# Casting the expert tables of an encoder layer: the same rows, copied in another order

**Profile.** The page is one execution under the profiler, slowest core; times in us unless marked ns, Lnnn a source line. Parts: engine busy times, 40 slices in busy tenths (PEclk is TensorE's granted clock), DMA queues, the critical chain, the costliest instruction groups (busy, mean ns, idle before and its releaser), DMA issues.

```text
span 3367.8 us, 51449 instructions; the slowest of 8 cores (3325.3 to 3367.8 us)
## 1 busy us (share of the span) xinstructions
PE 2872.1 (85%) x15665; PEld 1499.4 (45%) x15665; DVE 2170.6 (64%) x6477; ACT 1299.0 (39%) x2135; POOL 97.8 (3%) x183
## 2 busy tenths in 40 slices
PE   4979995665464639999999999999999999999998
PEld 2543334443353415455544455454555445444443
DVE  4644555559696957887768888875787664333334
ACT  2759994433342422222224432223442222431114
POOL 1000000000000000000000000000000000000000
PEclk7989998787676769999999999999999999999999
DMA  8758698445998996656666566666566566555551
GB/s 141 136 89 132 94 143 127 76 126 154 173 199 185 184 260 205 202 190 230 211 208 191 183 232 198 206 214 189 191 216 206 178 196 218 167 188 194 188 188 69
DMA packets 236010, 595.61 MB, mean 177 GB/s; under 512 B 14304, under 2 KB 159200, under 8 KB 212576
## 3 DMA queue, kind: packets, MB, share of 16 engines
q1 hardware_dynamic: 208816, 423.03, 39.8%
q0 software_dynamic: 26928, 169.29, 25.7%
HBM read 569.01 MB, written 175.18 MB: 221 GB/s over the span
## 4 chain that ended last, share of the span: by engine, by line
PE 55%; DMA 14%; DVE 13%; ACT 8%; issue 6%; another core or an unknown queue 3%; SPq 1%; DVEq 0%; POOL 0%; ACTq 0%; POOLq 0%
PE p_all L887 21%; PE p_all L878 20%; ACT s_arena L938 7%; DMA s_arena<-u 7%; DVE s_arena L1151 7%; PE p_all L860 5%; PE p_all L660 3%; DMA s_arena<-x 2%; DMA s_arena<-rden 2%; DMA s_arena<-w_ukv 1%; PE p_all L909 1%; PE p_all L775 1%; DMA gmat<-s_arena 1%; DMA rden<-s_arena 1%
## 5 line engine op out<-in xcount | busy, mean ns | idle before, releaser
L938 ACT ACTIVATE s_arena<-p_all 128x512 bf16<-128x512 f32 (+9 forms) x1728 | 1084.8, 731 | 1865.9 <-PE p_all L878 1308.4
L1151 DVE TENSOR_TENSOR s_arena<-s_arena 128x1024 bf16<-128x1024 bf16 (+9 forms) x1800 | 981.5, 578 | 625.3 <-ACT s_arena L938 517.5
L878 PE MATMUL p_all<-s_arena 128*128 128x512 bf16 x4096 | 976.7, 382 | 26.1 <-DMA s_arena<-u 25.9
L887 PE MATMUL p_all<-s_arena 128*128 128x512 bf16 x4096 | 967.7, 380 | 0.0
L878 PEld LDWEIGHTS p_all<-s_arena 128*128 128x128 bf16 x4096 | 401.0, 99 | 515.6 <-issue 50.6
L887 PEld LDWEIGHTS p_all<-s_arena 128*128 128x128 bf16 x4096 | 406.0, 99 | 439.9 <-issue 2.3
L1151 DVE TENSOR_TENSOR s_arena<-s_arena,p_all 128x512 f32<-128x512 f32 x544 | 369.8, 684 | 213.8 <-PE p_all L887 211.8
L860 PE MATMUL p_all<-s_arena 128*128 128x128 bf16 x2048 | 282.7, 295 | 121.8 <-DVE s_arena L1151 106.8
L860 PEld LDWEIGHTS p_all<-s_arena 128*128 128x128 bf16 x2048 | 225.9, 117 | 187.6 <-issue 148.9
L1250 DVE RECIPROCAL s_arena<-p_all 64x512 f32<-64x512 f32 x32 | 107.4, 3356 | 112.6 <-PE p_all L723 112.6
L712 PE MATMUL p_all<-s_arena 96*128 96x512 bf16 x512 | 154.8, 384 | 1.6 <-ACT s_arena L938 1.6
(11 more groups left out here) (107 smaller groups left out, 1522.9 us busy)
## 6 DMA issues: line engine op xcount, KB each, us to landing
s_arena<-u SPq DMA_DIRECT2D x256, 512.0 KB, 5.9
s_arena<-v SPq DMA_DIRECT2D x64, 2048.0 KB, 9.3
gmat<-s_arena POOLq DMA_DIRECT2D x64, 1024.0 KB, 6.6
s_arena<-gmat SPq DMA_DIRECT2D x64, 1024.0 KB, 12.0
u<-peer_u POOLq DMA_DIRECT2D x32, 1024.0 KB, 15.8
v<-peer_v POOLq DMA_DIRECT2D x32, 1024.0 KB, 25.3
s_arena<-x SPq DMA_DIRECT2D x32, 512.0 KB, 8.8
scores<-s_arena SPq DMA_DIRECT2D x16, 1024.0 KB, 13.4
```

The costliest lines, as they stand in the source:

```text
L878: ins = h.matmul(pt, lhsT=Ub[q % 3][:, k % 2, c * 128:(c + 1) * 128], rhs=XT[:, :, c, :], start=c == 0, stop=c == 7)
L887: ins = h.matmul(pt, lhsT=Wb[gc % 2][:, c, t * 128:(t + 1) * 128], rhs=Vb[gc % 2][:, c, cg * 512:(cg + 1) * 512], start=c == 0, stop=c == 7)
L938: return h.activation(out=out, in_=in_, func=func, **kw)
L1151: return h.tensor_tensor(out=out, in0=in0, in1=in1, op=op)
```

**Starting point.**

| what | before |
|---|---|
| time, median of 3 runs (lowest to highest) | 3363.07 us (3358.37 to 3402.44) |
| the profiled execution's own time | 3369.32 us |
| its span on the slowest core (all cores) | 3367.8 us (3325.3 to 3367.8) |
| TensorE, VectorE, ScalarE busy | 85%, 64%, 39% of the span |
| software DMA queue (q0) | 26,928 packets, 169.29 MB |
| first product of the dense PEER layer starts | 1253.13 us |

**Reference program.**

```python
def peer_ffn(xn, w_q, keys1, keys2, u_tab, v_tab):   # u_tab, v_tab: (16384, 1024) float32
    q = (xt @ w_q).reshape(T, PEER_HEADS, 2, PEER_HALF)
    s1 = jnp.einsum('thd,kd->thk', q[:, :, 0], keys1)
    s2 = jnp.einsum('thd,kd->thk', q[:, :, 1], keys2)
    # the 16 best pairs of keys per head: expert numbers eidx, softmax weights g
    ...
    def chunk(args):
        xc, ec, gc = args
        a = jax.nn.gelu(jnp.einsum('td,thkd->thk', xc, u_tab[ec]), approximate=False)
        return jnp.einsum('thk,thkd->td', gc * a, v_tab[ec])
```

**Change tried.** A cast still covers the same 512 rows of a table and ends in one semaphore increment. Both its sides are now described as 4 x 128 rows, so that after row 0 comes row 4, then row 8, and rows 1, 5, 9 follow later: no two rows that come after each other in the description are neighbours in memory. A row is 4 KB in float32 and 2 KB in bfloat16.

```diff
         def cast():
 
             dst, src, rs = next(casts)
-            h.dma_start(out=dst[rs, :], in_=src[rs, :]).then_inc(sig("uv16", 16).sem, 16)
+            h.dma_start(out=dst[rs, :].rearrange("(p b) n -> b p n", b=4), in_=src[rs, :].rearrange("(p b) n -> b p n", b=4)).then_inc(sig("uv16", 16).sem, 16)
```

**Forecast.** It took nearly full DMA engines, shared by casts, stores and loads, to bound the tile-by-tile stage. Waits cut by 35 to 50 us, less 10 to 20 us given back, made about 28 us less: 3335 us, range 3265 to 3415.

**Outcome.** Run time stayed within half a per cent, up by 0.5%.

The changed kernel took 3381.94 us (median of 6 runs, lowest 3374.48), the kernel before 3364.99 us (median of 6, lowest 3358.37). The ratio is 1.005, with a 95% interval of 1.0031 to 1.0069: a small loss, about 17 us, clear of noise. Some executions of either kernel ran at a lower clock on one or both dies; they are in the medians, but left out of all ratios. Two figures given for the kernel before are to be corrected: 8 casts belong to the projection and 25 to the tile-by-tile stage, not 10 and 23; and on the profiled core the first product of the dense layer starts at 1209.1 us, while 1253.13 us is where the chain of waits comes back to it after a load of `u`.

The account below looks back on a forecast made before the run.

Parts of the forecast that it names:

- the way to the other side: Tile-by-tile stage: casts on 4 of 16 engines hold up gmat stores and score loads, some 100 us; over 2% slower: 0.15.
- a third to a half would go, 35 to 50 us: Tile-by-tile stage: of 102.65 us of waits on h_mid stores and x loads, 35 to 50 us would go.
- The first half of the mechanism: Tile-by-tile stage: engines alternating between queues after each packet let small stores through sooner; SP queue waited 150.6 us on h_mid.
- the casts matter mainly in the tile-by-tile stage: Before the dense PEER layer, casts matter mainly from about 840 to 1200 us; VectorE stalls roughly a quarter of 340 us.
- 28 us of gain: Whole kernel: the waits saved, less what the packets and last casts give back, make about 28 us less, 3335 us.
- one packet a row, 32,768 in all: Software queue: one packet per row, 512 a cast, 32,768 in all, against 26,928 in the whole queue before.
- gave back 10 to 20 us: Tile-by-tile stage: extra packets on nearly full engines, and last casts gating the first load of u, cost 10 to 20 us.

**Why the prediction was wrong.**

**What the measured loss is.** The kernel became 17 us slower, 3381.94 us for 3364.99. The main cause is the outer dimension of 4: with it a cast runs on about 4 of the 16 DMA engines. A lone cast held a DMA share of 0.28 and moved 53 GB/s, where it had been 0.83 to 1.02 and 175 GB/s. The same rows described with an outer dimension of 16 took 0.9905 of the time before (0.988 to 0.993), the change as made 1.005, and packets as large as before on four engines 1.0242. The Trainium skill, page "DMA: Bandwidth & Descriptors", section "Why a DMA increments its semaphore by 16 and not by 1", states that a DMA takes the largest number of engines up to 16 that divides the slowest dimension of both sides; by that rule 4 x 128 rows get 4 engines and 16 x 32 get 16. The traces agree: a share of 0.28 of 16 engines is 4.5. The section has an exception for some copies of the software queue, which get 16 all the same; these casts were not among them.

**Where it is lost.** The prediction named four engines only as the way to the other side, with a price of 100 us in the tile-by-tile stage, and had no term for them in its sum. The loss lies in the dilated attention, which went from 224.3 to 256.2 us. GpSimd, which issues the casts, stands idle 48.6 us before the last cast of the full attention; the load of w_out that follows in program order is issued at 516.8 us, and VectorE waits 42.7 us for it. With that load put ahead of the last three casts the wait was 2.0 us and the stage 240.0 us; with the old form in the full attention alone the stage took 230.9 us. So 25 of the 32 us come with the 22 casts of the full attention, and about half of the 32 is the place of that load behind them; how the four engines cost the other half was not taken apart.

**The step that failed: of 102.65 us of waits on stores and loads in the tile-by-tile stage, "a third to a half would go, 35 to 50 us".** The first half of the mechanism was right: with packets of one row the SP queue no longer waited on stores to h_mid (150.6 us before, no row after), and the Trainium skill, the same page, section "Queues, rings and completion order", says that an engine goes round its queues packet by packet; this trace agrees. With packets as large as before on four engines the waits on h_mid stood at 169.6 us. But the 35 to 50 us came out as 0.6: the tile-by-tile stage took 470.8 us before and 470.2 us after, and 469.6 to 477.1 us in all seven kernels that kept every cast there, with small packets or large, on 4 engines or on 16. The waits moved to the other queue: ScalarE waited 125.2 us for stores to gmat, 12.8 before. With the 25 casts of this stage left out it took 414.8 us, at a DMA share of 0.41 for 0.86. So the casts cost this stage 56 us and their form costs it nothing; that it is the amount of transfer that it pays for is the likeliest reading, and no run moved less with the same number of casts. I had read waits on the chain as removable without asking what shared the engines with them. (The sum of 102.65 us also left out one load of x of 23.27 us on the same stretch of the chain.)

**A gain that was missed.** The prediction said that the casts matter mainly in the tile-by-tile stage. In the projection a load of x, issued just after three casts, took 36.08 us of the chain; with row packets it no longer did, and the full attention ended at 479.1 us in place of 498.2. The change made in the projection's 8 casts alone took 0.9952 of the time before (0.9918 to 0.9985).

**The sum.** 19 us won up to the end of the full attention, 32 lost in the dilated attention and 3 won in the other two stages make 10 us of loss in the mean of the cores, where 28 us of gain were forecast; the time of the slowest core, over several runs, is 17 us longer. The forecast of 3335 us was 47 us too low. The range, 3265 to 3415 us, held the time; the direction was wrong.

**The number of packets.** The prediction took one packet a row, 32,768 in all. The software queue got 129,024 more than before. The prediction gave back 10 to 20 us for its packets and for the last casts; neither shows in the stage where it was booked. But the held GpSimd is in part theirs: it was held at 2,048 packets a cast on four engines, and not ahead of w_out at 512 packets a cast on 16 engines, nor with large packets on four. Many packets on 16 engines were not tried.

**What to carry to other kernels.**

When a DMA's description is rearranged, look at its outermost dimension first: measure one that runs alone, its share and its GB/s, and make that dimension 16 if the order of the rows allows it. Small packets in a background queue took waits away from the other queue here, but where the engines were nearly full in either form they only handed them to whoever stood behind in their own; the gain here came where the engines were less full, in the projection. And a queue that issues background copies and a load that others need is only as quick as its slowest copy: put the needed load first.

**What the runs showed of the hardware.**

A cast on four engines came with three further packets of under 512 bytes for each packet of data. In the changed kernel the software queue has 129,024 packets more than before, of which the packets under 512 bytes are 98,304 (112,608 less 14,304), three for each of the 32,768 rows; they carry 0.39 MB (169.68 less 169.29), about 4 bytes each. With large packets on four engines there are 6,144 more (20,448 less 14,304), three for each of 2,048. With 16 engines there are none: 14,304 as before. Why was not tried. Three is also what comes out if each of the 12 engines without data gets as many small packets as each of the four with data, but no view shows which engine a packet ran on.

GpSimd's time for issuing a cast rose with the packets: 0.49 us before (32 packets a cast), 0.61 us with large packets on four engines (128), 0.63 us with row packets on 16 (512), 1.11 us with row packets on four (2,048). In the full attention of the changed kernel it was held after every seventh cast, 14,336 packets. Its instructions in that stage (start us, us, what, idle time before and what ended it):

```profile
312.05 1.11 POOL L577 DMA_DIRECT2D u<-peer_u  x1 [9.88 <-PE p_all L723]
336.51 2.21 POOL L577 DMA_DIRECT2D u<-peer_u  x2 [23.36 <-PE p_all L723]
...
389.05 1.11 POOL L577 DMA_DIRECT2D u<-peer_u  x1 [9.89 <-PE p_all L723]
415.95 2.20 POOL L577 DMA_DIRECT2D u<-peer_u  x2 [25.79 <-PE p_all L723]
```

The profile puts these waits down to TensorE, but two casts then come at once: the wait for TensorE was long over, and something else held GpSimd. That its queue had no room for more packets is an inference; no run measured it.
